# Streaming the columns of the projection matmuls in another order, in runs of 2 to 128

## What was changed

A helper `strided` views the columns as `q` groups of `step` runs of `run` columns and streams, for each place in the group, the run at that place of every group. Both the moving operand and the result of the matmul are viewed so; each column's result still lands in its own place. Each stage gets its own pair of run and step. The up projections alternate between the two halves of the activation by runs of 64, 16 and 128 columns in their three parts (256 before). The first four chunks, the attention's output, the keys and values, the second block's query and gate of the last layer and the last four units of the end are as before.

```diff
+UP_RUN = (64, 16, 128)
+DOWN_RUN = ((4, 32), (32, 4), (8, 2))
+
+def strided(x, s):
+    if s is None:
+        return x
+    run, step = s
+    return x.rearrange("p (q s c) -> p s q c", s=step, c=run)

 # tok_unit(..., s=None)
-                        mm = pe.matmul(ps[:, bank + tok, :], xs[x], w[:, r % 4, i, :],
+                        mm = pe.matmul(strided(ps[:, bank + tok, :], s), xs[x], strided(w[:, r % 4, i, :], s),
 # chan_unit(..., s=None)
-                            mm = pe.matmul(ps[:, bank + c, 0:n_tok], ws[w], x[:, 2 * r + i, 0:n_tok],
+                            mm = pe.matmul(strided(ps[:, bank + c, 0:n_tok], s), ws[w], strided(x[:, 2 * r + i, 0:n_tok], s),
 # up_unit(..., run=T), the product with the high weights
-                    return pe.matmul(both, whi[:, r % 4, i, c * P:c * P + P], xt_[:, :, k * T:k * T + T],
+                    x = xt_[:, :, k * T:k * T + T]
+                    return pe.matmul(both.rearrange("p b (q c) -> p q b c", c=run), whi[:, r % 4, i, c * P:c * P + P],
+                                     x.rearrange("p b (q c) -> p q b c", c=run),
 # v_chunk
-                    tok_unit(G_IN + c, r, xth, xtl, 2 * r, 2 * par, r == 0, r == 7)
+                    tok_unit(G_IN + c, r, xth, xtl, 2 * r, 2 * par, r == 0, r == 7, s=(2, 2))
 # u_chunk
-                    tok_unit(G_IN + 8 + c, r, xth, xtl, 2 * r, 2 * par, r == 0, r == 7)
+                    tok_unit(G_IN + 8 + c, r, xth, xtl, 2 * r, 2 * par, r == 0, r == 7, s=(16, 2))
 # output of the first mixer (G_OUT)
-                             chunk=0 if n == 3 and t == 15 else None)
+                             chunk=0 if n == 3 and t == 15 else None, s=(64, 2))
 # up, first call of a pair; the second has run=UP_RUN[p] as well
-                                tile=TILES0["n2"] + 2 * r if first and p == 0 else None)
+                                tile=TILES0["n2"] + 2 * r if first and p == 0 else None,
+                                run=UP_RUN[p])
 # down
-                    tok_unit(*at(gd, t), hth, htl, 2 * r, 2 * (n % 2), r == 0, r == 2 * nf - 1)
+                    tok_unit(*at(gd, t), hth, htl, 2 * r, 2 * (n % 2), r == 0, r == 2 * nf - 1, s=DOWN_RUN[p])
 # first attention's projections (G_A)
-                              resid=24 if chunk is None else None)
+                              resid=24 if chunk is None else None, s=(8, 2))
 # its gate (G_GATE)
-                    chan_unit(*at(G_GATE, t), xmh, xml, L, 0, t % 8 == 0, t % 8 == 7, 12 + t // 8, True)
+                    chan_unit(*at(G_GATE, t), xmh, xml, L, 0, t % 8 == 0, t % 8 == 7, 12 + t // 8, True, s=(4, 2))
 # second attention's output (G_BOUT), chunks 1 to 3
-                    tok_unit(G_BOUT + j, r, obh, obl, 2 * r, 2 * (j % 2), r == 0, r == 7)
+                    tok_unit(G_BOUT + j, r, obh, obl, 2 * r, 2 * (j % 2), r == 0, r == 7, s=(128, 2))
```

More of the change, by code:

```diff
@@ L1864, in _, with tok_unit @@
         def _(pe):
-            def tok_unit(G, r, xh, xl, k0, bank, first, last, chunk=None, step=P, tile=None):
+            def tok_unit(G, r, xh, xl, k0, bank, first, last, chunk=None, step=P, tile=None, s=None):
                 pe.wait_ge(lo_ready, units_before(G) + (r + 1))
@@ L1906, in halves, with chan_unit @@
                         mm.then_inc(sem("pair_done"), 1)
-            def chan_unit(G, r, xh, xl, n_tok, bank, first, last, chunk=None, counted=False, resid=None):
+            def chan_unit(G, r, xh, xl, n_tok, bank, first, last, chunk=None, counted=False, resid=None, s=None):
                 pe.wait_ge(lo_ready, units_before(G) + (r + 1))
@@ L1924, in chan_unit, with up_unit @@
                 mm.then_inc(unit_used, 1)
-            def up_unit(G, r, bank, first, last, resid=None, tile=None):
+            def up_unit(G, r, bank, first, last, resid=None, tile=None, run=T):
                 pe.wait_ge(lo_ready, units_before(G) + (r + 1))
@@ L2196, in pair @@
                     for r in range(8):
-                        up_unit(gu + f * 2 + 1, r, 4, r == 0, r == 7)
+                        up_unit(gu + f * 2 + 1, r, 4, r == 0, r == 7, run=UP_RUN[p])
                 pair(0, True)
```

## The computation

```python
# first block
z = gelu(h @ w_in); u, v = split(z)            # 2048 -> 2 * 4096
v = rmsnorm(v); s = einsum(w_s, v) + b_s
h = h + m2 * ((u * s) @ w_out)                 # 4096 -> 2048
z = dwconv(h @ w_up); g, v = split(z)          # 2048 -> 2 * 5632
h = h + m5 * ((silu(g) * v) @ w_down)          # 5632 -> 2048
# second block, 272 tokens
q, k, v, gate = split(rms_norm(x) @ a_w_in, 4)
x = x + (rms_norm(diff_attention(q, k, v)) * silu(gate)) @ a_w_out
k, v = split(rms_norm(x) @ w_kv)
q, gate = split(rms_norm(x) @ b_w_in)
x = x + (swa_sink_attention(q, k, v) * silu(gate)) @ b_w_out
return rms_norm(x, final_norm)
```

## Where the time went without the edit

| what | value |
|---|---|
| median of two runs | 2301.32 us |
| profiled execution, its own time | 2300.85 us |
| its span in the trace | 2298.9 us |
| instructions | 34559 |
| TensorE matmul busy | 2263.2 us (98%) |
| VectorE busy | 1566.7 us (68%) |
| ScalarE busy | 1135.6 us (49%) |
| share of TensorE in the chain that ended last | 85% |
| mean granted TensorE clock | 0.995 |

### One profiled run, no edit

One profiled execution on the slowest core, in us unless ns is written; L12 is line 12 of the kernel. 1 busy time (PEld: TensorE's weight loads), 2 busy tenths in 40 slices (PEclk: granted clock), 3 DMA queues, 4 the chain that ended last, 5 costly groups with the idle time before them and its releaser, 6 DMA issues.

```text
span 2298.9 us, 34559 instructions
## 1 busy us (share of the span) xinstructions
PE 2263.2 (98%) x13313; PEld 1982.6 (86%) x13313; DVE 1566.7 (68%) x2108; ACT 1135.6 (49%) x1700; POOL 102.9 (4%) x202
## 2 busy tenths in 40 slices
PE   6999999999999999999999999999999999999998
PEld 5888888888888888888888889999999999878987
DVE  6988777777798865667656776666566645655755
ACT  3455444444465543555345554544544445565544
POOL 0010100111100000000000001000000000100000
PEclk9999999999999999999999999999999999999999
DMA  9999788798867756555655655444444454544453
GB/s 384 407 387 379 253 272 267 248 325 312 300 220 272 249 192 195 188 185 182 201 185 189 211 171 177 153 147 147 142 152 139 156 165 153 175 131 126 132 185 126
DMA packets 230041, 493.05 MB, mean 214 GB/s; under 512 B 9682, under 2 KB 12520, under 8 KB 226824
## 3 DMA queue, kind: packets, MB, share of 16 engines
q1 hardware_dynamic: 210384, 432.05, 54.8%
q0 software_dynamic: 14272, 50.99, 6.7%
q10 hardware_dynamic: 5256, 8.20, 1.0%
HBM read 488.49 MB, written 2.10 MB: 213 GB/s over the span
## 4 chain that ended last, share of the span: by engine, by line
PE 85%; DVE 7%; DMA 5%; issue 2%; ACT 1%; SPq 0%; POOLq 0%; DVEq 0%; ACTq 0%
PE ps L1873 30%; PE ps L1920 22%; PE ps L1934 14%; PE ps L1939 7%; PE ps L2421 4%; DMA ada<-in_ada_w 4%; DVE acc L1195 2%; DVE wlo L1127 2%; PE ps L2244 1%; DVE acc L1136 1%; PE ps L2406 1%; PE ps L2263 1%; PE ps L2052 1%; DMA raw<-in_a_w_in 1%; PE ps L2390 1%
## 5 line engine op out<-in xcount | busy, mean ns | idle before, releaser
L1127 DVE TENSOR_TENSOR wlo<-raw,whi 128x1024 fp32r<-128x1024 f32 x720 | 872.2, 1222 | 497.9 <-ACT whi L582 495.8
L582 ACT ACTIVATE whi<-raw 128x1024 fp32r<-128x1024 f32 x720 | 756.8, 1057 | 806.7 <-PE ps L1873 398.1
L1934 PE MATMUL ps<-xt__59,whi 128*128 128x512 f32 x1408 | 446.3, 396 | 1.2 <-DVE h L1345 0.7
L1873 PE MATMUL ps<-whi,xt__59 128*128 128x512 f32 x1024 | 328.2, 396 | 3.2 <-DVE xt__59 L1264 3.2
L1920 PE MATMUL ps<-xmh__60,whi 128*128 128x272 f32 x1088 | 322.7, 297 | 0.6 <-DVE h L1345 0.3
L1939 PEld LDWEIGHTS ps<-xt__59,wlo 128*128 128x128 f32 x1408 | 264.6, 188 | 59.4
L1920 PE MATMUL ps<-xmh__60,wlo 128*128 128x272 f32 x1088 | 314.9, 289 | 0.0
L1920 PE MATMUL ps<-xml__61,whi 128*128 128x272 f32 x1088 | 313.0, 288 | 0.0
L1939 PE MATMUL ps<-xt__59,wlo 128*128 128x256 f32 x1408 | 282.1, 278 | 0.0
L1873 PEld LDWEIGHTS ps<-whi,xt__59 128*128 128x128 f32 x1024 | 193.6, 189 | 43.5 <-issue 3.7
L1934 PEld LDWEIGHTS ps<-xt__59,whi 128*128 128x128 f32 x1408 | 217.1, 189 | 5.8 <-DVE h L1345 2.2
(11 more groups left out here) (338 smaller groups left out, 3254.4 us busy)
## 6 DMA issues: line engine op xcount, KB each, us to landing
raw<-in_a_w_in SPq DMA_DIRECT2D x128, 1024.0 KB, 5.2
raw<-in_ffn_w_up SPq DMA_DIRECT2D x88, 1024.0 KB, 5.0
ada<-in_ada_w POOLq DMA_DIRECT2D x96, 512.0 KB, 4.5
raw<-in_a_w_out SPq DMA_DIRECT2D x48, 1024.0 KB, 5.9
raw<-in_ffn_w_down SPq DMA_DIRECT2D x44, 1024.0 KB, 5.1
mods<-in_ada_w SPq DMA_DIRECT2D x64, 512.0 KB, 10.1
raw<-in_b_w_in SPq DMA_DIRECT2D x32, 1024.0 KB, 5.3
ada<-in_ada_w SPq DMA_DIRECT2D x16, 1024.0 KB, 8.7
```

The source lines that it names most:

```text
L582: act.activation(whi[:, r % 4], raw[:, r // 2, r % 2], ACT.Copy).then_inc(hi_ready, 1)
L1127: dve.tensor_tensor(wlo[:, r % 4], raw[:, r // 2, r % 2], whi[:, r % 4].bitcast(F32), ALU.subtract).then_inc(lo_ready, 1)
L1873: mm = pe.matmul(ps[:, bank + tok, :], xs[x], w[:, r % 4, i, :], start=first and i == 0 and n == 0, stop=last and i == 1 and n == 2)
L1934: return pe.matmul(both, whi[:, r % 4, i, c * P:c * P + P], xt_[:, :, k * T:k * T + T], start=first and i == 0, stop=last and i == 1, skip ...
```

## Measured

New time over old: 1.0505, so slower.

The change takes 2416.12 us (median of two runs, 2415.25 and 2416.99) where the kernel before took 2301.32 us: 1.0505 times as long, 95% interval 1.0488 to 1.0522, or 114.8 us more. The profiled execution has a span of 2413.3 us at a mean granted clock of 0.996.

A forecast was written before the change was run, and what follows sets the result against it. The prediction took TensorE to bound the kernel wherever the change acts. With no gain and no cost for the broken order, its terms summed to nought, giving 2301 us, between 2295 and 2345.

The forecast's parts named there:

- the matmuls bound the kernel and that a slower one shows in full: Changed stages: TensorE busy 98% of the span, every needed piece on the path setting the end, so slower streaming shows fully.
- the change leaves the granted clock, the instructions, the transfers and the waits alone: Whole kernel: no instruction added, no transfer moved, every wait kept, clock nine tenths or more before; only column order differs.
- nothing could be gained: Changed matmuls: they already stream near one column a cycle and the column count stays; faster by over 2% 0.02.
- the cost of the broken order: Changed matmuls: a broken column order likeliest streams no more slowly, adding nought, 2301 us; within 2% 0.74.
- no dearer per column than one run: Last layer's gate, two runs of 128 columns with a gap: 119 ns for 256 columns, taken as costing nothing extra.
- The prediction's other way: All changed stages: each jump between runs costs one cycle (0.42 ns), about 145 us, 2446 us; slower by over 2% 0.24.
- The milder form: Runs of two columns alone pay for jumps: 98,000 jumps or 41 us, 2342 us; no separate chance given.
- a sum of nought: Whole kernel: the likeliest case adds nothing to the time, 2301 us; within 2% 0.74.

## Looking back

### Why the prediction was wrong

**The cause.** The change made the kernel 114.8 us slower, and three quarters of that came because TensorE read a moving operand of fp32r columns at half pace where it took them two at a time and left the next two for a later pass: in the v chunks, the one stage with runs of two, a matmul of 512 columns went from 227 to 452 ns, 87.0 us over 384 matmuls, all of it on the chain that set the end. With that stage alone put back to one run the kernel took 2329.67 us, 86.5 us less than the change. It is the reading and not the writing: with only the result written in the broken order the kernel took 2301.01 us, with only the operand read in it 2411.81 us (the up projections as before in both). And it is the visit of only two columns to a group of four neighbouring columns (16 bytes), not the jump: runs of four with every other group left out took 232 ns, and pairs read twice over before moving on (0 1 0 1 4 5 4 5) took 227 ns with 255 jumps, while runs of two with six columns left out took 461 ns. The same order in another stage, whose moving operand is a finished activation, took it from 126 to 243 ns for 272 columns. Every run of columns that was tried began at a multiple of its own length in the operand, and none had single columns or threes, so that the group is exactly four columns, and where it begins, fits these numbers but is not shown apart from them.

**That the matmuls bound the kernel and that a slower one shows in full** was right. TensorE's busy time grew by 116.3 us and the kernel by 114.8; nothing was hidden, and less than 2 us came back in shorter waits.

**That the change leaves the granted clock, the instructions, the transfers and the waits alone** was right: the clock is 0.996 where it was 0.995, and the instructions of each engine and the bytes moved are the same. That nothing could be gained was right but for 2.4 us, by which the attention's input stage with runs of eight came out shorter.

**The step that failed** is the cost of the broken order, which the prediction put at nothing and so forecast 2301 us. That rested on one row with a broken order, the last layer's gate with two runs of 128 columns, and carried its pace over to runs of 2 to 16, of which the prediction itself said that no row shows any. The 119 ns for 256 columns stand before and after, but "no dearer per column than one run" holds only against the 272 columns: the same trace has 256 columns in one run, the up projections' products with the low weights, at 115 ns. And the row speaks for long runs: 64 and 128 columns cost nothing in the change either. It says nothing about an order in which neighbouring columns of one short group are read far apart. With no row, the pace of the v chunks was unknown, and the range up to 2345 us was too narrow for that.

**The rivals had the wrong unit.** The prediction's other way was a charge of one cycle for each jump between runs. Priced at about 145 us in all, it came nearer to the 114.8 us than nothing did, but by errors that partly cancelled: it gave 41 us to the v chunks, which cost 87, 54 us to the channel stages with runs of 8 and 4, which cost nothing (-2.8 us), and 29 us to the down projections, which cost 19. The milder form, 41 us for the runs of two alone, named the right stage and half of its price: 225 ns over 255 jumps is 0.88 ns for each. For the large cost, what counts is how many columns are read in one visit to a group of four. A jump between whole groups cost from nothing, in the channel stages, to 0.3 or 0.4 ns (42 ns over 127 jumps in the first down part, 11 to 13 over 31 in the u chunks), so there the priced cycle of 0.42 ns was not far off.

**Groups of 16 bytes, and writes in runs.** The Trainium skill, page "SBUF — State Buffer", section "Specifications (TRN2)", gives SBUF lines of 16 bytes, and says that full bandwidth needs at least two hits per line and that each cross to a new line pays a penalty. The runs fit the line, four fp32r columns, but two hits were not enough here: runs of two hit each line twice at every visit and ran at half pace, 452 ns instead of 227; the full pace came back with four columns at each visit. The Trainium skill, page "PSUM — Partial Sum Buffer", section "Specifications (TRN2)", gives lines of 8 bytes there and says that any pattern that is not contiguous slows matmuls significantly. The run that wrote the result alone in runs of 2 to 128 columns does not agree: every stage kept its pace, 227 ns for 512 columns and 126 for 272, and the kernel took 2301.01 us beside 2299.85 before. No run wrote single columns.

**What stays open.** The other 28 us: runs of 4 with a step of 128 columns (269 ns, 15.8 us), runs of 16 with a step of 32 (238 to 240 ns, 9.4 us) and the alternation of two halves by 16 columns (240 instead of 233 ns, 4.2 us). The first two come from the reading, for they are the same with the operand alone read in the broken order; for the third, reading and writing were not separated. Neither the number of jumps nor a charge on jumps of 128 bytes or more explains them: with runs of four the same 127 jumps took 225 ns at a step of 16 columns, 243 at 32 and 269 at 128. Open too is why two groups read by halves in turn (0 1 256 257 2 3 258 259) take 328 ns, between the full pace and the half.

### What to carry to other kernels

When a matmul's moving operand is read through a view, look at what its innermost runs cover: fp32r columns read in whole groups of four cost at most a fifth more here and mostly between nothing and 5%, and half groups cost the stage up to twice its time. A view on the result is another matter and cost nothing that can be seen at every run length tried, 2 to 128 columns, so an order that is needed can be made there. And where no row of a profile shows the form that a change brings in, a sum of nought is a guess: such a term wants a range as wide as a doubling of the stage that carries it, here 87 us.

### What the runs showed of the hardware that was not expected

- 512 fp32r columns in one run take 227 ns; by pairs with the next pair left out 452 ns, by pairs with three pairs left out 461 ns, and by pairs read twice over 227 ns.
- Writing the result in runs of two columns cost nothing that can be seen (227 ns), and neither did runs of 4, 8, 16, 32, 64 and 128.
- 272 columns in runs of 8 with a step of 16 take 125 ns, a shade less than the 126 ns in one run, 2.4 us over the stage of 2304 matmuls.
- Runs of four are not all alike: 232 ns at a step of 8 columns, 225 at 16, 243 at 32, 269 at 128.
